# Layer 1's neighbourhood attention: weighing a unit one step later, with the turn of the maps behind the scores

**Profile.** How to read it: one execution, slowest core, us unless ns; L and a number is a source line. 1 busy time by engine, 2 the same in 40 slices (tenths; PEclk the granted TensorE clock), 3 DMA queues, 4 the chain that set the end, 5 groups by cost and what they waited for, 6 DMA issues and landing times.

```text
span 3537.2 us, 60646 instructions
## 1 busy us (share of the span) xinstructions
PE 3431.5 (97%) x24330; PEld 2996.5 (85%) x24330; DVE 1629.6 (46%) x2808; ACT 1194.4 (34%) x1860; POOL 1164.0 (33%) x805
## 2 busy tenths in 40 slices
PE   8999989999999999999999999999999999999998
PEld 6778788888888888788888889879999998778887
DVE  5967645555211222776741245556312455563121
ACT  4544433333111111454432223364212233542122
POOL 1221122213222233222344453224544532245453
PEclk9999999999999999999999999999999999999999
DMA  5310000002422411111222222112222221122222
GB/s 233 114 66 31 32 2 2 14 29 86 167 91 100 172 66 59 54 48 44 72 92 99 95 98 76 48 49 73 89 95 89 94 74 49 49 78 96 94 100 90
DMA packets 65449, 274.70 MB, mean 78 GB/s; under 512 B 9840, under 2 KB 10992, under 8 KB 62064
## 3 DMA queue, kind: packets, MB, share of 16 engines
q1 hardware_dynamic: 61280, 268.53, 21.4%
q10 hardware_dynamic: 3984, 3.53, 0.3%
HBM read 269.93 MB, written 2.10 MB: 77 GB/s over the span
## 4 chain that ended last, share of the span: by engine, by line
issue 51%; PE 22%; POOL 18%; DVE 6%; ACT 1%; POOLq 0%; PEld 0%; PEldq 0%; DVEq 0%; ACTq 0%
POOL w_lo L387 18%; PE ps L404 10%; PE ps L1557 3%; DVE arena L1845 1%; DVE arena L1831 1%; PE ps L503 1%; PE ps L2086 1%; PE ps L2094 1%; PE ps L2102 1%; PE ps L1640 1%; DVE arena L1901 0%; PE ps L1618 0%; POOLq L382 0%; PE ps L1628 0%; DVE arena L1850 0%
## 5 line engine op out<-in xcount | busy, mean ns | idle before, releaser
L387 POOL TENSOR_TENSOR w_lo<-raw,w_hi 128x512 fp32r<-128x512 f32 (+1 forms) x760 | 1102.7, 1472 | 2139.8 <-ACT w_hi L327 2139.8
L327 ACT CAST w_hi<-raw 128x1024 fp32r<-128x1024 f32 (+1 forms) x380 | 419.9, 1105 | 1583.4 <-PE ps L404 1262.3
L404 PE MATMUL ps<-act_hi,w_hi 128*128 128x512 f32 (+2 forms) x2048 | 578.8, 337 | 9.3 <-POOL w_lo L387 3.7
L404 PE MATMUL ps<-act_lo,w_hi 128*128 128x512 f32 (+2 forms) x2048 | 576.5, 336 | 0.0
L404 PE MATMUL ps<-act_hi,w_lo 128*128 128x512 f32 (+2 forms) x2048 | 576.1, 336 | 0.0
L404 PEld LDWEIGHTS ps<-act_hi,w_hi 128*128 128x128 f32 x2048 | 359.9, 188 | 63.4 <-issue 23.5
L404 PEld LDWEIGHTS ps<-act_hi,w_lo 128*128 128x128 f32 x2048 | 362.2, 188 | 41.8
L404 PEld LDWEIGHTS ps<-act_lo,w_hi 128*128 128x128 f32 x2048 | 362.1, 188 | 40.8
L404 PE MATMUL ps<-ff_hi,w_hi 128*128 128x512 f32 (+2 forms) x1056 | 297.1, 335 | 0.0
L404 PE MATMUL ps<-ff_hi,w_lo 128*128 128x512 f32 (+2 forms) x1056 | 297.1, 335 | 0.0
L404 PE MATMUL ps<-ff_lo,w_hi 128*128 128x512 f32 (+2 forms) x1056 | 296.9, 335 | 0.0
(11 more groups left out here) (493 smaller groups left out, 6084.6 us busy)
## 6 DMA issues: line engine op xcount, KB each, us to landing
raw<-in_gu SPq DMA_DIRECT2D x176, 512.0 KB, 3.5
arena<-in_ada SPq DMA_DIRECT2D x24, 2048.0 KB, 8.5
raw<-in_dn SPq DMA_DIRECT2D x64, 704.0 KB, 4.0
raw<-in_in SPq DMA_DIRECT2D x56, 512.0 KB, 3.5
raw<-in_even_in SPq DMA_DIRECT2D x28, 512.0 KB, 3.5
raw<-in_odd_in SPq DMA_DIRECT2D x24, 512.0 KB, 3.5
raw<-in_out SPq DMA_DIRECT2D x16, 512.0 KB, 3.5
raw<-in_even_out SPq DMA_DIRECT2D x8, 512.0 KB, 3.5
```

The costliest lines, as they stand in the source:

```text
L327: act.copy(w_hi[:, j, 0:cols], raw[:, j, 0:cols]).then_inc(s["hi_ready"], 1)
L387: ins = pool.tensor_tensor(w_lo[:, j, c], raw[:, j, c], w_hi[:, j, c].bitcast(F32), ALU.subtract)
L404: mm = pe.matmul(ps[:, 2 * j + b, 0:cn], wt[:, j, w], acts[:, k, c0:c0 + cn], start=(k == 0 and wt is w_hi and acts is hi), stop=(k == kt ...
```

**Timings so far.**

- time, median of 3: 3531.85 us (3528.3 to 3537.35)
- the profiled execution's own time: 3539.27 us
- its span in the profile: 3537.2 us
- TensorE matmul, busy: 3431.5 us (97%)
- TensorE weight load, busy: 2996.5 us (85%)
- VectorE, busy: 1629.6 us (46%)
- ScalarE, busy: 1194.4 us (34%)
- GpSimd, busy: 1164.0 us (33%)

**Computes.**

```python
def neighbourhood_attention(q, k, v, k_ctx, v_ctx, rpb):
    ...
    def row_block(r):
        ...
        s_lat = jnp.einsum('bhqd,bhrkd->bhqrk', q_r, k_b).astype(f32) * scale + bias.astype(f32)
        s_lat = jnp.where(col_mask[:, None, :], s_lat, -jnp.inf).reshape(b, h, GRID_W, wr * GRID_W)
        s_ctx = jnp.einsum('bhqd,bhkd->bhqk', q_r, k_ctx).astype(f32) * scale
        p = jax.nn.softmax(jnp.concatenate([s_lat, s_ctx], axis=-1), axis=-1).astype(v.dtype)
        p_lat = p[..., :wr * GRID_W].reshape(b, h, GRID_W, wr, GRID_W)
        return (jnp.einsum('bhqrk,bhrkd->bhqd', p_lat, v_b)
                + jnp.einsum('bhqk,bhkd->bhqd', p[..., wr * GRID_W:], v_ctx))
```

**Modification.** In a step TensorE now weighs unit u-2, scores unit u and turns unit u-1; before, it turned u-1, scored u and weighed u-1. ScalarE copies the turned maps of u-1 behind the squares of the item, right ahead of the exponential of u. VectorE normalises u-1 and takes u-2 ahead of the shift of u; before, it normalised u behind `finish` and took u-1 last. The last unit is weighed behind the loop.

```diff
             def step(u, beats=0):
-                if u:
-                    turn(u - 1, beats)
+                if u >= 2:
+                    weigh(u - 2)
                 if u < UNITS:
                     scores(u)
                 if u:
-                    weigh(u - 1)
+                    turn(u - 1, beats)
...
                 step(u, {28: 5, 29: 7}.get(u, 0))
                 for k in NEAR_PARTS.get(u - 1, ()):
                     out_part(k)
+            weigh(UNITS - 1)
...
                     if at and (at - 1) % ITEMS < 3:
                         root(at - 1)
-                    if u:
-                        copy(u - 1)
                     if at >= 2 and (at - 2) % ITEMS < 3:
                         rounded(at - 2)
...
                     if i < 3:
                         square(at)
+                    if u:
+                        copy(u - 1)
                     if u is not None:
                         exp(u)
...
+                    if u:
+                        normalise(u - 1)
+                        if u >= 2:
+                            take(u - 2)
                     if u is not None:
                         shift(u)
                     if at:
                         finish(at - 1)
-                    if u is not None:
-                        normalise(u)
                     if at >= 2 and (at - 2) % ITEMS < 3:
                         low(at - 2)
-                    if u:
-                        take(u - 1)
             finish(NITEM - 1)
             for u in range(28, UNITS + 1):
+                normalise(u - 1)
+                take(u - 2)
                 if u < UNITS:
                     shift(u)
-                    normalise(u)
-                take(u - 1)
+                else:
+                    take(UNITS - 1)
```

**Outcome.** Run time went up by 0.53%.

The changed kernel takes 3552.88 us (median of 5 executions, 3550.26 to 3555.04) where the kernel before, beside it, takes 3534.73 us: the ratio is 1.0053, with a 95% interval of 1.004 to 1.0066. It is slower by 18.2 us, half a per cent, and that is clear of the noise. The profiled execution's span is 3549.5 us (3537.2 before), and layer 1's attention accounts for more than this difference. From the first product of an item (L2555) to the first product of the projection that follows the attention (L422), the profiles show 302.0 us before and 316.8 us after, 14.8 us more. The medians lie some 3 us further apart than that; what makes these 3 us is not shown.

The account below looks back on a forecast made before the run. TensorE, busy 97% of the span, was taken to bound the kernel. A new wait of 12 us less gains of 7 and 1 us made +4 us: 3536 us, range 3523 to 3547 us.

Parts of the forecast that it names:

- a new wait (+12): TensorE's turn behind item 3 waits for normalise behind a second finish: some 1.8 us in each of seven heads, about 12 us.
- a gain in the heads (-7): Most of the 9.3 us idle before weigh, waiting for ScalarE's copy of the turned maps, goes: 7 us won.
- a gain behind the last head (-1): Behind the last head, where turn waited for VectorE, 1 us more is won.
- no other step in the heads would wait for `normalise`: In the heads' other steps a long product of TensorE covers VectorE's lag.
- The strongest way to faster: Root and reciprocal start earlier, wait about 0.3 us a head, all 9.3 us return, 2 us at end: near 3521 us.

**Why the prediction was wrong.**

The forecast was 4 us more, the sum of a new wait (+12), a gain in the heads (-7) and a gain behind the last head (-1); measured were 18.2 us more. The wait was foreseen. Two other steps failed: the wait was priced at its length alone, without the half clock that can follow it, and the gain of 1 us behind the last head was a loss of 2.9 us.

**The main cause, which was foreseen.** The change made the kernel slower because `normalise`, which feeds TensorE's `turn`, moved on VectorE behind work that nobody was waiting for so soon: a second `finish` of more than 4 us, a low part and an eviction. TensorE stood for some 1.83 us once in each of seven heads, about 12.8 us in all. With that one `normalise` a head moved ahead of the second `finish`, and nothing else changed, the kernel fell from 3548.51 to 3532.71 us, and with every `normalise` back in its old place to 3529.88 us, where the kernel before took 3535.04 us. The prediction's "some 1.8 us once in each of seven heads, about 12 us" is this wait, at its measured size, and it was right that no other step in the heads would wait for `normalise`. The Trainium skill (PSUM — Partial Sum Buffer, "Engine vs sequencer instructions") says that VectorE's queue is strictly first in, first out; the trace agrees: an operation whose input was ready at 1620.09 us began at 1627.55 us.

**A term that was missing: the clock.** The sum priced the wait at its length alone. But in three of seven heads of the first profile the gap was followed by products at half clock (granted 0.50, one matmul in 0.43 us and not 0.23), 1.6 us lost each time, 4.8 us in all; a second profile of the same kernel had one such head. The seven heads had none in the profiles of the three kernels without the wait: the kernel before, the one with every `normalise` back, and the one with a single `normalise` moved ahead. With dummy matmuls in the gap, the spells were gone from the heads of the one profile taken, and the median was 5.0 us lower, though the intervals of the two times overlap. So the gap's price is its length plus a chance of a slow stretch behind it, and how many of the timed executions' heads had one is not known. The Trainium skill (TensorE: Matmul & The Clock Gate, "What's actually happening") says that TensorE's clock is gated to one of two levels by how busy it has been; the two levels are what the rows show.

**A term with the wrong sign: the part behind the last head.** It was put down as a gain of 1 us, "where turn waited for VectorE", and cost 2.9 us (26.2 to 29.1 us). The term had little to rest on: before the change turn waits there for VectorE once, for 0.2 us. The same mechanism works there without any item: `normalise(u-1)` (L2781 and L2783 below) opens the next round, behind the low parts of the projection (L913), which wait for ScalarE. VectorE in this part, after the change:

```profile
1725.30 1.29 DVE L913 TENSOR_TENSOR act_lo<-arena,act_hi 128x512 fp32r<-128x512 f32 x2 [2.07 <-ACT act_hi L908]
1726.51 0.15 DVE L2781 RECIPROCAL small<-small 128x1 f32<-128x1 f32 x1
```

And TensorE, whose turn of that unit follows:

```profile
1727.33 0.63 PE L2601 MATMUL ps<-base,arena 128*128 128x128 f32 x4 [0.52 <-DVE arena L2783]
```

There are three such waits, 2.4 us together. With `normalise` back in its place the order is the other way round, and the part takes 26.8 us; the remaining 0.6 us come with the rest of the new order:

```profile
1708.52 0.16 DVE L2781 RECIPROCAL small<-small 128x1 f32<-128x1 f32 x1 [0.88 <-ACT arena L2692]
1708.71 0.48 DVE L2783 TENSOR_SCALAR arena<-arena,small 128x512 f32<-128x512 f32 x1
1709.12 1.28 DVE L913 TENSOR_TENSOR act_lo<-arena,act_hi 128x512 fp32r<-128x512 f32 x2
```

The prediction followed `normalise` through the seven heads and did not do so for the last rounds.

**The gain: right in kind, somewhat too large.** It was taken as 7 us in the heads, from 9.3 us of idle time ahead of `weigh`. With the waits out of the way the items took 270.0 us against 275.8 us: 5.8 us. The idle row was no measure of the gain: it counts gaps of the weight load too, and fell only from 9.3 to 5.0 us. The new order also gives part of its gain back: from item 3's first product to item 4's it takes 6.38 us without the wait, against 5.91 us before.

**The sum in the items**, by the first profile: seven waits of 1.83 us (12.8) and three spells of 1.6 us (4.8), less 5.8 us, make 11.8 us; measured 11.9 us (287.7 against 275.8). Behind them come 2.9 us, which makes the 14.8 us by which the two profiles differ in the attention. The forecast's +12 - 7 - 1 = +4 us falls 10.8 us short of that: 4.8 us are the clock, 3.9 us the last part, and the rest the wait and the gain, each off by about 1 us. The medians lie 18.2 us apart, and 13.5 us when both kernels were timed again; the profiles don't show what makes that difference.

**The strongest way to faster**, near 3521 us, rested on the wait shrinking to 0.3 us because root and reciprocal start earlier. They could not help: behind the eviction of item 2 VectorE went on from one `finish` into the next without a pause (evict 1621.88, reciprocal 1622.21 us). Its figure also lacks a term of its own: seven waits of 0.3 us are 2.1 us, and 3531.85 + 2.1 - 9.3 - 2 is 3522.7 us.

**What to carry to other kernels.**

When a software pipeline is made one stage deeper, look at each engine's own line: the stage that feeds the scarce engine should stand ahead of long work that nobody needs soon, and steps that are left out (here the one without a unit) are where two long pieces fall together. Follow the moved operation through the last rounds too, since other work stands beside it there. Price a new wait of TensorE at more than its length: here four gaps in fourteen were followed by a stretch at half clock.

**What the runs showed of the hardware.**

An idle gap of 1.68 us in TensorE's row was followed by a half-clock stretch in three of seven heads of one execution and in one of seven of another, with nothing changed in the kernel. What decides between the two is not shown. In the same heads of the three kernels without the gap there was no such stretch. Dummy matmuls that fill the gap, seven of 128 columns in 1.72 us, were followed by no such stretch in the seven heads of the one profile taken.

VectorE's reciprocal of 128x512 float32 numbers took 3.34 us, where the product with the gain over as many numbers took 0.75 to 1.10 us; the reciprocal is the longest piece of the work that the new wait was made of.
